# Stage borders reordered with kept banks, and half of the last stage's input-only projection computed inside the delta rule and returned through memory

### What is the reference?

```python
def mixer_output(u, v, h_b, o, w_s, b_s, ln_v_g, ln_v_b, hn_g, w_out):
    y_a = spatial_gating(u, v, w_s, b_s, ln_v_g, ln_v_b)
    y_b = head_norm(h_b, hn_g).astype(o.dtype) * jax.nn.sigmoid(o)
    return jnp.concatenate([y_a, y_b], axis=-1) @ w_out
...
def channel_mlp(h, w1, b1, w2, b2):
    return jnp.square(jax.nn.relu(h @ w1 + b1)) @ w2 + b2
...
def second_block(...):
    for i in range(DEPTH_2):                        # 2 layers
        h = rms_norm(x, norm_g[i])
        z = h @ w_in[i]
        z_a, z_b, z_c = split_cols(z, (RWKV_IN_WIDTH, DSA_IN_WIDTH, DIL_IN_WIDTH))
        y_a = rwkv7_branch(z_a, ...)                # the delta rule
        y_b = dsa_branch(z_b, ...)
        y_c = dilated_branch(z_c, ...)
        y = jnp.concatenate([y_a, y_b, y_c], axis=-1)
        x = x + y @ w_out[i]
        gate = jax.nn.sigmoid(rms_norm(x, ple_norm_g[i]) @ ple_w_gate[i])
        x = x + gate * (p[i] @ ple_w_proj[i])       # p: an input, 1024 x 256
    return rms_norm(x, final_norm_g)
```

### What does the change do?

- Borders: a barrier stands only ahead of the first block; the numbers of a stage's semaphores are held back until a later block has begun.
- Chain and mid: the output gates (`o`) of all 8 tiles, not of 6, are projected in the chain; the statistics and group norms of mid's first two tiles move to the end of the chain.
- mlp: the two last gains (multiply and add) of every tile move from POOL to DVE; the order of some products changes; the last transposes are mixed with the first 5 tiles of the first chunk of win2 (`win_tile`), whose PSUM bank stays held over the border. The tail of layer 0 does 2 such tiles for layer 1.
- win2: the squares of the keys run before the last eviction rather than behind it; the first 5 (2) tiles are only evicted.
- rwkv: 16 quarters of `p @ w_proj`, for tiles 4 to 7, two in each tile's rounds, evicted by ACT, stored to memory and loaded by the tail into `hT`. The tail computes `wp` for tiles 0 to 3 alone.
- dil: some pieces of the opening and of the last rows change places.

```diff
+        self.nc, self.name, self.stack, self.numbers, self.sems = nc, name, ExitStack(), ExitStack(), []
+
+    @staticmethod
+    def release():
...
-        self.nc.all_engine_barrier()
+        Phase.blocks += 1
+        if Phase.blocks == 1:
+            self.nc.all_engine_barrier()
         return self.nc.Block()
 
...
@@ -348,7 +361,7 @@
 
 TILES = [0, 1] + [NTC + t for t in (0, 7, 1, 6, 2, 5, 3, 4)]
 ZIN_CHUNKS = (1536, 1024, 1792, 0, 512, 2048)
-LATE_FROM = 2
+LATE_FROM = 0
 MID_ORDER = (3, 4, 0, 1, 2, 5, 6, 7)
 
...
@@ -1001,6 +1079,12 @@
                     if i + 3 < NT:
                         state(i + 3)
                     output(i)
+                dve.wait_ge(M["const_in"], START + N_MID_CONST * DMA)
+                mid_statistics(dve, s, M, 0)
+                mid_statistics(dve, s, M, 1)
+                for n in range(2):
+                    mid_slopes(dve, s, M, n)
+                    mid_gains(dve, s, M, n)
 
             @block.scalar
...
@@ -2013,6 +2083,19 @@
                     else:
                         m7.then_inc(done, 1)
 
+                def win_tile(u):
+                    if u == 0:
+                        pe.wait_ge(taken_a, START + 2 * WIN_AHEAD[0])
+                        pe.wait_ge(Z["win_w"][0], START + DMA)
+                    if u in (0, 2):
+                        pe.wait_ge(pair_copied, START + 7 + u // 2)
+                    else:
+                        pe.wait_ge(pair_summed, START + {1: 22, 3: 24, 4: 23}[u])
+                    for k in range(KC):
+                        mm = pe.matmul(bk[:, u if u < 3 else u + 1, 0:win_cols], hT[:, k, u * P:(u + 1) * P], win_wt[:, k, 0:win_cols], start=k == 0, stop=k == KC - 1)
+                    if u == WIN_AHEAD[0] - 1:
+                        mm.then_inc(win_made, 1)
+
                 def turn(n, h, bank):
                     pe.wait_ge(xn_ready, START + n + 1)
                     if 2 * n + h >= 1:
@@ -2043,9 +2126,14 @@
                         for h in range(2):
                             if TURN_AT[m][h] == n:
                                 turn(m, h, TURN)
-                for n in (6, 7):
-                    turn(n, 0, TURN)
-                    turn(n, 1, B5)
+                for u in range(4):
+                    win_tile(u)
+                turn(6, 0, TURN)
+                turn(6, 1, B3)
+                win_tile(4)
+                turn(7, 0, TURN)
+                turn(7, 1, B3)
+                pe.wait_ge(win_made, START + 1)
 
 
 def first_block(nc, A, S, hT, Z):
...
+        PL_AT = (9, 11)
         first_in, const_in, in_ = L["rw_first"], L["rw_const"], L["rw_in"]
         (wd_turned, wdT_ready, lowrank, pre, halved, sig, cums, cums_out, ex_ready, fn_ready, f_ready, x4_ready, r6_ready,
          step) = (O.sem[n] for n in O.NAMES)
...
@@ -2572,6 +2675,13 @@
                         yield from take_S(n - 1, 1)
                         yield from take_y(n - 1)
 
+                def take_projected(f):
+                    i, q = divmod(f, 4)
+                    act.wait_ge(pl_made, START + f + 1)
+                    if i >= 2:
+                        act.wait_ge(pl_stored[i % 2], START + DMA)
+                    act.activation(pl[:, i % 2, quarter(q)], pl_bank, ACT.Copy).then_inc(pl_taken, 1)
+
                 for n in range(NT + 1):
                     if n + 1 < NT:
                         low(n + 1)
@@ -2595,6 +2705,8 @@
                                 take_T(n, k)
                                 if k >= 3:
                                     next(rest, None)
+                                if k in PL_AT:
+                                    take_projected(2 * n + PL_AT.index(k))
                         for _ in rest:
...
@@ -2750,6 +2862,17 @@
                     yield
                     carry(n, 1)
                     yield
+
+                def projected(n, k):
+                    f = 2 * n + PL_AT.index(k)
+                    i, q = divmod(f, 4)
+                    if f == 0:
+                        pe.wait_ge(W["loaded"][2], START + 2 * DMA)
+                    pe.wait_ge(pl_taken, START + f)
+                    pe.wait_ge(t_out, START + (K + NG) * n + NG + k - 1)
+                    for j in range(2):
+                        mm = pe.matmul(pl_bank, W["pT"][:, j, (NT // 2 + i) * P:(NT // 2 + i + 1) * P], W["proj"][:, j, quarter(q)], start=j == 0, stop=j == 1)
+                    mm.then_inc(pl_made, 1)
 
                 pe.wait_ge(first_in, START + N_FIRST * DMA)
                 pe.wait_ge(zeroed, START + 1)
@@ -2781,6 +2904,10 @@
                             if k + 1 < K:
                                 make_P(n, k + 1)
                             next(rest, None)
+                            if k in PL_AT:
+                                projected(n, k)
+                            if k - 2 in PL_AT:
+                                pe.wait_ge(pl_taken, START + 2 * n + PL_AT.index(k - 2) + 1)
                             make_T(n, k)
                     for _ in rest:
...
@@ -3430,8 +3568,12 @@
             residual(1)
             sp.dma_start(g[:, 0, :], rows_to_all(A["ple_norm_g_2"][l])).then_inc(g_in, DMA)
             sp.dma_start(g[:, 1, :], rows_to_all(A["final_norm_g_2"] if last else A["norm_g_2"][l + 1])).then_inc(g_in, DMA)
+            for i in range(NT // 2):
+                sp.wait_ge(W["pl_stored"][i % 2], START + 2 * DMA)
+                at = slice((NT // 2 + i) * P, (NT // 2 + i + 1) * P)
+                sp.dma_start(hT[:, :, at], S["pl"][i * P:(i + 1) * P, :].rearrange("p (k t) -> p k t", t=P)).then_inc(W["pl_in"], DMA)
             for p in range(NT + 2):
...
@@ -3547,7 +3689,10 @@
                 for c in range(2):
                     at = sg[:, c * COL:(c + 1) * COL].rearrange("p (k t) -> p k t", t=P)
                     dve.wait_ge(sigmoid, START + 2 * n + c + 1)
-                    dve.wait_ge(projected, START + 2 * n + c + 1)
+                    if n < NT // 2:
+                        dve.wait_ge(projected, START + 2 * n + c + 1)
+                    else:
+                        dve.wait_ge(W["pl_in"], START + NT // 2 * DMA)
                     ins = dve.tensor_tensor(at, at, hT[:, 4 * c:4 * c + 4, n * P:(n + 1) * P], ALU.mult)
                 ins.then_inc(gated, 1)
                 dve.wait_ge(gated, START + n + 1)
@@ -3664,8 +3809,6 @@
                     deviations(p + 2)
                 if 0 <= p + 1 < NT and p != 0:
                     take(1, p + 1)
-                if p + 5 < NT:
-                    take_projected(p + 5)
                 if 0 <= p - 1 < NT - 1:
                     sigmoids(p - 1)
 
...
+                    for u in range(WIN_AHEAD[l + 1]):
+                        win_tile(u)
                 if two and not last:
                     turn(3, p - 2, xb_ready, xb)
                 if one and now:
                     gate_product(p - 1, 0)
                 if 0 <= p + 1 < NT:
                     turn(1, p + 1, merged, yr[:, (p + 1) % 2, :])
-                if p + 5 < NT:
-                    proj_product(p + 5)
                 if one and now:
                     gate_product(p - 1, 1)
+            if not last:
+                pe.wait_ge(win_made, START + 1)
 
 
 WIN_CHUNKS = [("idx", DSA0 + 384, 296), ("qkv", DSA0, 384), ("dg", DSA0 + 680, 256), ("", DIL0, 384), ("v", 2 * RW, RW), ("", DIL0 + 384, 384),
               ("g", 3 * RW, RW), ("gate", DIL0 + 1152, 384), ("low", 4 * RW, P), ("r", 0, RW), ("k", RW, RW), ("", DIL0 + 768, 384)]
 KEPT = list(range(NT - 3, NT))
+
+
...
@@ -3846,8 +4006,12 @@
             def _(pe):
                 def half(i, t, q0):
                     w, u = CHUNKS[i][2], i * NT + t
+                    if u < AHEAD:
+                        if q0 > 0:
+                            pe.sem_inc(made, 1)
+                        return
                     if q0 == 0:
-                        if t == 0:
+                        if t == 0 or u == AHEAD:
```

More of the change, by code:

```diff
@@ L829, in mid_squash, with mid_statistics, mid_slopes, mid_gains @@
 def mid_squash(act, M, n):
-    act.wait_ge(M["o_in"][n % 2], START + (n // 2 + 1) * DMA)
+    act.wait_ge(M["o_in"][n % 2], START + n // 2 * DMA)
     act.activation(M["o"][:, n % 2, :], M["o"][:, n % 2, :], ACT.Sigmoid).then_inc(M["sigmoid"], 1)
+def mid_statistics(dve, s, M, n):
+    j, st, mv = n % 2, M["st"], M["mv"]
+    dve.wait_ge(M["z_in"][n % 3], START + (n // 3 + 1) * DMA)
+    if n >= 2:
+        dve.wait_ge(M["vn_scaled"], START + n - 1)
+        dve.wait_ge(M["hs_scaled"], START + n - 1)
+    dve.bn_stats(st[:, j, 4, :], M["uv"][n % 3][:, 1, :])
+    dve.wait_ge(M["h_sum"], START + n + 1)
+    for q in range(4):
+        ins = dve.bn_stats(st[:, j, q, :], M["H"][:, MID_ORDER[n], 0, q * P:(q + 1) * P])
+    s(ins)
+    for q in range(5):
+        ins = dve.bn_aggr(mv[:, j, q, :], st[:, j, q, :])
+    s(ins)
+    dve.tensor_scalar(M["sd"][:, j, :], mv[:, j, :, 1], LN_EPS, None, ALU.add).then_inc(M["var0"], 1)
+def mid_slopes(dve, s, M, n):
```

(64 more changed lines are left out.)

239 lines of the change are left out of this document (139 added, 100 removed).

### What did one profiled run look like?

How to read it: one execution, slowest core, us unless ns; L and a number is a source line. 1 busy time by engine, 2 the same in 40 slices (tenths; PEclk the granted TensorE clock), 3 DMA queues, 4 the chain that set the end, 5 groups by cost and what they waited for, 6 DMA issues and landing times. The chain is left out here.

```text
span 3749.1 us, 57557 instructions
## 1 busy us (share of the span) xinstructions
PE 3496.2 (93%) x22856; PEld 2198.0 (59%) x22856; DVE 2162.8 (58%) x4623; ACT 1116.3 (30%) x2465; POOL 514.3 (14%) x324
## 2 busy tenths in 40 slices
PE   7999978999999997999998888998999998888998
PEld 5464444884478544655655776444655655777444
DVE  3255556446764574489977663342389977663343
ACT  2222344220122011320125555222330115555222
POOL 0020232000110010002221211210002221221210
PEclk9999989999999998999999999999999999999999
DMA  7343433234423443013333205111112332313310
GB/s 254 127 132 94 142 104 121 82 107 172 185 93 112 157 164 116 29 51 106 99 97 119 77 21 170 59 64 65 30 51 85 101 103 91 106 32 113 118 64 23
DMA packets 238730, 378.20 MB, mean 101 GB/s; under 512 B 30838, under 2 KB 168062, under 8 KB 237462
## 3 DMA queue, kind: packets, MB, share of 16 engines
q1 hardware_dynamic: 238478, 374.63, 30.3%
HBM read 291.89 MB, written 69.08 MB: 96 GB/s over the span
## 5 line engine op out<-in xcount | busy, mean ns | idle before, releaser
L3855 PE MATMUL win_acc<-across_room,across_hT 128*128 128x384 f32 (+3 forms) x2976 | 876.8, 455 | 3.8 <-PEq L83 3.8
L3855 PEld LDWEIGHTS win_acc<-across_room,across_hT 128*128 128x128 f32 x2976 | 543.4, 191 | 331.7 <-issue 14.9
L2828 DVE TENSOR_SCALAR_CACHE_REDUCE win_over<-d_sc,win_mid 128x384 uint8<-128x384 f32 (+5 forms) x384 | 337.9, 942 | 29.0 <-DVE win_mid L2839 28.6
L3693 PE MATMUL tail_wo<-tail_w_out,across_room 128*128 128x512 f32 x512 | 226.5, 596 | 6.1 <-DVE across_room L3525 6.1
L3916 ACT ACTIVATE layer_spare<-win_acc 128x384 f32<-128x384 f32 (+1 forms) x138 | 64.2, 465 | 550.0 <-PE win_acc L3855 550.0
L3704 PE MATMUL tail_wg<-tail_w_gate,across_room 128*128 128x512 f32 x512 | 224.5, 593 | 2.0 <-DVE across_room L3525 2.0
L1930 PE MATMUL mlp_bk<-across_hT,across_room 128*128 128x256 f32 x768 | 171.0, 379 | 0.0
L3693 PEld LDWEIGHTS tail_wo<-tail_w_out,across_room 128*128 128x128 f32 x512 | 96.7, 191 | 123.5 <-issue 123.5
L3704 PEld LDWEIGHTS tail_wg<-tail_w_gate,across_room 128*128 128x128 f32 x512 | 96.1, 190 | 117.1 <-issue 117.1
L1930 PEld LDWEIGHTS mlp_bk<-across_hT,across_room 128*128 128x128 f32 x768 | 146.1, 190 | 19.6
L3791 POOL TENSOR_TENSOR win_zp<-win_zp,layer_spare 128x3072 f32<-128x3072 f32 (+1 forms) x8 | 44.8, 5598 | 817.5 <-DMA win_zp<-s_z 817.5
(11 more groups left out here) (585 smaller groups left out, 6624.0 us busy)
## 6 DMA issues: line engine op xcount, KB each, us to landing
across_room<-in_w SPq DMA_DIRECT2D x96, 1024.0 KB, 6.9
across_room<-in_w_in SPq DMA_DIRECT2D x18, 1536.0 KB, 8.4
s_z<-layer_spare SPq DMA_DIRECT2D x14, 1536.0 KB, 7.2
across_room<-in_w_ada SPq DMA_DIRECT2D x8, 2048.0 KB
across_hT<-s_z SPq DMA_DIRECT2D x16, 832.0 KB, 4.7
win_zp<-layer_spare SPq DMA_DIRECT2D x8, 1344.0 KB
tail_w_out<-in_w_out SPq DMA_DIRECT2D x4, 2048.0 KB, 10.9
tail_w_gate<-in_ple_w_gate SPq DMA_DIRECT2D x4, 2048.0 KB, 19.9
```

Source lines behind the costliest of these rows:

```text
L2828: s.put(dve.tensor_scalar(over[q][:, :], sc[q][:, :], mid[:, q:q + 1], 0.0, ALU.is_gt, ALU.add, accum_out=cnt[:, q:q + 1]))
L3693: mm = pe.matmul(wo[:, c, :], yT[:, n % 2, q, :], W["out"][:, q, c * COL:(c + 1) * COL], start=q == 0, stop=q == KC - 1)
L3855: mm = pe.matmul(acc[:, u % RING, 0:w], hT[:, k, t * P:(t + 1) * P], wt[:, i % 2, k, 0:w], start=k == 0, stop=k == KC - 1)
```

### How long did it take before?

| | |
|---|---|
| measured time, median of 3 (range) | 3755.13 us (3754.75 to 3756.08) |
| the profiled execution: its time, its span | 3750.38 us, 3749.1 us |
| TensorE matmul (PE) busy | 3496.2 us, 93% |
| VectorE (DVE) busy | 2162.8 us, 58% |
| ScalarE (ACT) busy | 1116.3 us, 30% |
| GpSimd (POOL) busy | 514.3 us, 14% |
| mean TensorE clock granted | 0.978 of full |

### What happened to the run time?

Faster: a run takes 3.0% less time than it did.

The changed kernel takes 3643.09 us (median of 3 runs, 3642.36 to 3646.89) against 3755.13 us before, a ratio of 0.9704 with a 95% interval of 0.9682 to 0.9726: 112 us less. The forecast was 3695 us with a range down to 3668, so the way was right and the gain was nearly twice the forecast one.

A forecast was written before the change was run, and what follows sets the result against it. TensorE, busy in 93% of the span, was taken to bound nearly all of the kernel. Gains of 11 + 24 + 13 + 8 + 8 = 64 us gave 3691 us, adjusted for waits returning elsewhere to 3695 us, range 3668 to 3722.

The forecast's parts named there:

- projection moved into rwkv: Tail and rwkv: projection products leave the tail, 27.4 us less, with 16 us lost in rwkv; net gain 11 us.
- end of mlp: five win2 tiles: End of mlp: five tiles of win2's first chunk, 5 x 4.0 = 20 us, fit into TensorE's wait.
- end of mlp: shorter norms, less clock loss: End of mlp: shorter final norms and less clock loss bring the estimate there to 24 us, 4 us beside the tiles' 20.
- start of mid: Start of mid, longest wait 13.3 us: norms done earlier should save 13 us.
- end of the first tail: End of the first tail, 9.2 us idle: two tiles fill it, 8 us.
- barriers and key squares: Borders: barriers dropped at 14 borders and earlier key squares give perhaps 8 us, a small part of each border's idle time.
- Four tiles leave the chain: Tail: four tiles' projections of 3.43 us leave the chain that ends last in each of two layers, 27.4 us less.
- 1.0 us per tile: rwkv: of 1.7 us of work added for each tile, 1.0 us is taken as lost, 16 us over 16 tiles.

### Why was the prediction right in its way and too small?

**The main cause.** The forecast was a gain of 60 us; 112 us were measured (3755.13 to 3643.09 us). The change made the kernel faster because TensorE's idle time fell from 252.9 to 158.1 us, which is 94.8 of the 103.6 us by which the profiled span fell. Its products are the same ones; some of them now stand in waits that used to be empty, or the waits got shorter because other engines work in another order. That TensorE bounds the kernel, and that only removed work in full stretches or filled waits count, was the first statement of the prediction, and it held.

The terms of the sum, and what was measured for each:

| term of the prediction | forecast, us | measured, us | by |
|---|---|---|---|
| projection moved into rwkv | 11 | 7 to 13 | putting it back into the tail |
| end of mlp: five win2 tiles | 20 | 20.2 | taking the tiles out |
| end of mlp: shorter norms, less clock loss | 4 | 12.9 to 16 | gains of mlp on POOL again (stage mlp, and the whole kernel) |
| start of mid | 13 | 9.0 (28.4 from zin to mid in all) | norms put back into mid; stage windows |
| end of the first tail | 8 | about 12, an estimate | stage windows of the kernel with the projection put back (16.5), less the key squares in them (4.8) |
| barriers and key squares | 8 | 6 for barriers, 21.2 for squares and datt's end | barriers put back; old order put back |

The parts overlap a little, so that the measured column is not to be added to the last us. The barriers, norms and projection are read from the stages of one trace each; their whole-kernel differences (9, 7.5 and 7 us) are within their uncertainty of some 10 us.

**The five tiles: right.** The first five tiles of the next stage's input projection, moved into the last norms of mlp, were scaled to 20 us from the tail's products and expected to fit into the wait. With these tiles alone taken out the kernel took 3665.87 us, mlp and win2 together 20.2 us more, and a wait of 16.1 us was open again. (One term was mis-sized all the same, the 4 us beside these 20; see the second point below.)

**The step that failed most: the barriers and key squares "give perhaps 8 us, a small part of each border's idle time".** The barriers alone are small, as said: with all of them back the kernel took 3655.18 us, and the borders grew by about 0.4 us each. But the squares of the keys, and the order at datt's end for which the prediction had no term, are not. Before, TensorE stood idle for 7.3 us at each of the two borders from win2 to datt, since ACT squared the keys only after its last eviction, and DVE's sums, a root and a reciprocal came behind. With the squares, and the order at datt's end, put back as they were, the kernel took 3665.48 us and the four stages 21.2 us more; the wait at the border rose from 2.2 to 6.9 us. Of the 21.2 us, 9.5 us lie in the win2 windows, which end with this wait, and 11.6 us in datt, where the order at its end and a lower clock behind the wait come together. So this term, with datt's end, came to about 27 us against 8. The trace of before had the border as a row (waits of datt's first matmul: total, times, longest), and it was priced as if it were barrier:

```profile
PE datt_acc L2931 <- PEq L83: 14.6, 2, 7.4
```

In the kernel after, POOL, ACT, TensorE and DVE still begin datt within 0.05 us of each other, POOL after 33 us of idle time: the engines meet at a stage's end without the barrier too, and only the work that ends last can shorten the wait.

**The second: the move of mlp's gains from POOL to DVE was priced as "shorter final norms" at the end of mlp.** It acts in the middle of mlp as well. While POOL multiplied or added over 128x1024 (2.6 to 2.9 us), DVE operations of 0.29 us took 2.3 to 2.4 us, and TensorE waited for the operands that DVE made behind them (8.8 us with the gains on POOL, 0.8 us with them on DVE). With the gains on POOL again the kernel took 3658.68 us, 12.9 us more in mlp and 2.6 in win2. The Trainium skill, "SBUF — State Buffer", section "Who interferes with whom", has a rule for this: "A DVE instruction with two SBUF inputs contends with a GpSimd instruction that reads SBUF". By the same section of the Trainium skill the order of issue decides which of the two blocks. The trace agrees with both: the stretched operations have two inputs in SBUF, begin after POOL's and end 0.15 us after it. A DVE operation that began 0.01 us ahead of POOL's kept its 0.68 us, and POOL's took 2.88 us.

**The third: at mid only the longest wait was taken, and all of it was put down to the norms.** The row for mid gave 20.4 us in 6 waits with 13.3 us as the longest; 7 us of waits inside the loop and the clock loss behind them were left out. With the norms of the first tiles put back in mid, 9.0 us returned, while 19.8 us of the gain from zin to mid stayed. Where the rest lies is read from the traces and not shown by a run of its own. TensorE's waits at mid's mixing products went from 20.4 us before to 1.1 us after. Of the 13.3 us that the prediction put down to the norms, 6.3 us passed before mid began, behind chain's last eviction and stores, and 7.0 us were norms. With the norms back in mid the two parts were 0.9 and 6.8 us: the gate tiles that now stand last in chain are not stored. The waits inside mid's loop were 3.0 us instead of 12.8. The moved gate tiles and the loop's order had no term in the prediction.

**The first tail's end** gained more than the 8 us forecast. The window used shows 9.2 us idle at a clock of 0.80; the two tiles (8.14 us of products) filled a wait of 7.5 us, and the low clock went with it, the window there now having 1.00. With the projection back in the tail, this tail and the win2 behind it took 287.97 + 451.66 = 739.63 us, against 756.11 before. But 4.8 of these 16.5 us belong to the key squares, whose wait ends this win2. That leaves about 12 us, with a barrier in it. No run took these two tiles out alone.

**The projection: right in its size, wrong in two of its steps.** "Four tiles leave the chain" gives 27.4 us in two layers. Only three of the four were in the way: the fourth stood at the tail's opening, in a wait for the first operand. In the second tail of the kernel before this is

```profile
3487.25 3.60 PE L3712 MATMUL tail_wp<-tail_w_proj,tail_pT 128*128 128x512 f32 x8
3493.87 6.67 PE L3693 MATMUL tail_wo<-tail_w_out,across_room 128*128 128x512 f32 x15 [3.02 <-DVE across_room L3525]
```

and in the kernel after

```profile
3397.37 6.19 PE L3836 MATMUL tail_bk<-tail_w_out,across_room 128*128 128x512 f32 x9 [6.61 <-DVE across_room L3667]
```

The wait grew from 3.0 to 6.6 us, as the 3.6 us product left it, and the 32 products behind it took 16.06 us instead of 13.97. So the tails save 3 x 3.43 = 10.3 us less some 2 us each, not 13.7; putting the projection back cost 7.2 and 9.1 us there. Against that, rwkv got 4.7 and 4.3 us longer, not the 8 us per layer that 1.0 us per tile makes. The two errors largely cancel, and that the 11 us came out near 7 to 13 is luck.

### What carries over to other kernels?

Where one engine bounds a kernel, list every wait of that engine with its total, not its longest one, and follow each back to the engine that ended it; a border's wait is mostly the last small operations of other engines and only to a small part the barrier. Then look for products that need nothing from this chain and put them there, and for work of the slow chain that can be done before the last eviction. An elementwise operation on POOL has a price on DVE in small operations that TensorE may be waiting for; look for DVE operations of one line with two very different durations.

### What did the runs show of the hardware?

- A DVE addition or subtraction over 128x128 with both inputs in SBUF took 0.29 us alone and 2.3 to 2.4 us when begun during a POOL operation over 128x1024; the POOL operation took 2.6 to 2.9 us beside such DVE work and 2.34 us at the end of mlp. The gain itself took 1.22 us on DVE.
- The granted clock fell to the lower of its two levels (half) after waits of TensorE of some us and did not rise again at once with the products behind the wait: before, 0.51 over the window of 25 us with 3.94 us busy at mlp's end, and 0.94 over the next one, in which TensorE was busy for 24.97 us; after, 1.00 in all of that stretch. Of 103.6 us, 8.8 us net is busy time made shorter; that this is the clock is inferred, as no run changed the clock alone. The same 610 products of datt took 82.16 us in a kernel in which the stage had a clock of 1.00 and 88.99 us in one with 0.91.
- A barrier of all engines cost 0.3 to 0.7 us (0.43 us on average over seven borders) where the engines already met at the end of the block: without it they still began the next stage within 0.05 us of each other, 0.5 us behind the last operation, and with it 0.9 us behind.
- Among rounds of dependent 64x64 products that showed TensorE 87% busy (199.38 of 229.18 us), 4 x 3.43 = 13.7 us of independent products added only some 4 us (the stages without them spread from 229.2 to 234.6 us, those with them from 232.3 to 237.0).
